# First layer's projection chunks in another order, with gates, decays, latent norms and rotary keys beside them

## The chip, the cores and the metric

One core of one Trainium2 chip runs the whole program in one launch. The metric is the device time of one execution in microseconds, here the median of three runs.

## What is computed

Two layers of a hybrid backbone over 5 tiles of 128 tokens (tile 0 is a context, tiles 1 to 4 the latent tokens), model width 1024. The first (even) layer, cut to the part that the change touches and shortened (the two scan directions and the cached context are left out):

```
qa, ka, va, ra, glf, glb, cq, ckv_raw, kr = split_cols(h @ w_in, EVEN_SPLIT)
la = log_sigmoid(low @ w_up + b_up) / 16
q_dec, k_intra = q * exp(cumsum(la)), k * exp(-cumsum(la))
k_state = k * exp(sum(la) - cumsum(la))
o = tril(q_dec @ k_intra.T) @ v + q_dec @ state
oa = rms_norm(o, g_go) * silu(ra)
c_kv = rms_norm(ckv_raw, g_ckv);  qb = rms_norm(cq, g_cq) @ w_uq
k = rms_norm(concat(c_kv @ w_uk, kr), g_kn)
out = concat(oa, ob) @ w_out
```

Here low is glf or glb, and the sums run over chunks of 64 tokens; k gets its rotary part and goes to the attention that gives ob. An expert stage (PEER, dense over 128 experts for the latent tokens) follows in each layer and takes most of the time.

## The kernel before, in words

The program is written by hand for each engine: one instruction list for TensorE (PE), VectorE (DVE), ScalarE (ACT), GpSimdE (POOL, which issues DMAs) and SyncE (SP, which issues DMAs). Engines meet through semaphores, and each engine takes its list strictly in order. `give` and `link` also make the issuing engine wait for its own instruction.

PSUM results go through two rings of two banks each. `open_d` takes the next bank of the ring that DVE empties, `open_a` of the one that ACT empties; each waits until the bank's last but one user has been copied out. `pair` is a third ring, of two pairs of banks. `copied()` waits until both rings are empty.

`project` (L447 on PE) multiplies the transposed tokens hT with the input weights, chunk by chunk (`EVEN_CHUNKS`, L60), five token tiles per chunk, eight matmuls over the 1024 rows per tile. A chunk's weights lie in slot 0 or 1 of `ring`; SP loads a chunk when the one two before it is done. DVE copies the even-numbered tiles out, ACT the others; the chunk with the `ra` columns (R0) goes to ACT alone, with Silu. On DVE, between the copies, stand 64 dot products (`later_dots`, L1570 to 1584) that make modulation vectors for later; POOL loads their weights into two halves of `gate`, four dots to a half, the next load when four are done. `later_mods` ends them.

`gla` (PE from L464, ACT from L1012, DVE from L1640) starts when every projection tile is copied out. PE transposes the 32 gate columns (L470), multiplies them with w_gu tile by tile (L474); DVE makes z = -|gate| and la = min(gate, 0)/16 (L1655 to 1657); ACT takes Exp (L1024) and Ln (L1025) of z; DVE adds it to la (L1649). Only two z buffers exist, in the idle memory of hT, where la lies too. Ahead of that ACT squares and sums the latents (L1018) and takes a root (L1019).

`decays(t)` multiplies la by triangular matrices (cum and rest, L482) and by an indicator (ind, L488, into the third bank use, so behind the copy of cum), and ACT takes four Exps (L1030 to 1035). `decayed(t)` on DVE (L1671) scales queries and keys. Then comes a loop over the tiles: decays of the next tile, two groups of transposes (L503), whose halves DVE (L1678, qdT) and ACT copy out, scores (L511), state updates (L520), masks (L1684), products (L529, copied by L1697). DVE also scales two latents per tile in the loop (`latents`, L1760) and does `key_ropes` (L1768 to 1781) in tile 3. The scan over the chunk states and the latent attention (`mla`) follow.

Of the kernel before, what the change touches and what calls it, by code (L numbers as in the profile page):

```python
# [15 lines left out]
P = 128  # L16
D = 1024
KD = D // P
NT = 5
# [40 lines left out]
EVEN_CHUNKS = [(0, 512), (512, 512), (1024, 512), (1536, 512), (2048, 96)]  # L60
# [14 lines left out]
def build_program(nc, a):  # L75

    ctx = ExitStack()
    with ctx:
# [51 lines left out]
        def views(base, *sizes):  # L130
# [20 lines left out]
        la, exps = idle[:, 0:NT * 512].rearrange("p (t n) -> p t n", t=NT), [  # L151
            (eb, en, es), tuple(idle[:, NT * 512 + 512 * i:NT * 512 + 512 * i + 512] for i in range(3))]
        zb = [idle[:, NT * 512 + 1536 + 512 * i:NT * 512 + 2048 + 512 * i] for i in range(2)]
# [6 lines left out]
        s_in = spare[:, 7680:8192].rearrange("p (d n) -> p d n", d=2)  # L160
        decay = sb("decay", [P, NT, 2, 2, 2])
# [164 lines left out]
        units = [(qt, v) for qt in range(NT) for v in range(2)]  # L326

# [25 lines left out]
        def _(pe):  # L353
# [96 lines left out]
            def project(chunks):  # L450
                copied()
                for n, (_, w) in enumerate(chunks):
                    weights = slot()[:, 0:KD * w].rearrange("p (k n) -> p k n", k=KD)
                    for t in range(NT):
                        to_d = (n * NT + t) % 2 == 0 and n != 2
                        out = open_d() if to_d else open_a()
                        for k in range(KD):
                            last = mm(out[:, 0:w], hT[:, k, P * t:P * (t + 1)], weights[:, k, :],  # L458
                                      start=(k == 0), stop=(k == KD - 1))
                        last.then_inc(sem["d_full" if to_d else "a_full"], 1)  # L460
                    slot_done()
                mark(("proj", layer[0]))

            def gla():  # L464
                copied()
                pe.wait_ge(sem["wgu_in"], 16)
                for tiles in ((0, 1, 2, 3), (4,)):
                    out = open_d()
                    for i, t in enumerate(tiles):
                        last = tr(out[0:32, P * i:P * (i + 1)], pe_[:, t, GL0:GL0 + 32], ident)  # L470
                    last.then_inc(sem["d_full"], 1)
                pe.wait_ge(sem["d_free"], me.n["d_full"])
                for t in range(NT):
                    mm(open_d()[:, :], glT[0:33, P * t:P * (t + 1)], wgu[0:33, :],  # L474
                       start=True, stop=True).then_inc(sem["d_full"], 1)

                def decays(t):
                    pe.wait_ge(*me.due("la_ready"))
                    for mats in (cum, rest):
                        out = open_a()  # L480
                        for d in range(2):
                            last = mm(out[:, 256 * d:256 * d + 256], mats[d], la[:, t, 256 * d:256 * d + 256],  # L482
                                      start=True, stop=True)
                        last.then_inc(sem["a_full"], 1)
                    out = open_a()
                    for d in range(2):
                        for q in range(2):
                            last = mm(out[:, 4 * d + 2 * q:4 * d + 2 * q + 2],  # L488
                                      la[:, t, 256 * d + P * q:256 * d + P * (q + 1)], ind, start=True, stop=True)
                    last.then_inc(sem["a_full"], 1)  # L490
                    mark(("exps", t))

                decays(0)
# [418 lines left out]
            for l in range(LAYERS):  # L912
# [7 lines left out]
                if l == 0:  # L920
                    project(EVEN_CHUNKS)
# [11 lines left out]
        def _(act):  # L933
# [73 lines left out]
            def project(chunks, dst):  # L1007
                for n, (at, w) in enumerate(chunks):
                    for t in range(NT):
                        if not ((n * NT + t) % 2 == 0 and n != 2):  # L1010
                            copy_a(dst[:, t, at:at + w], w, ACT.Silu if at == R0 and dst is pe_ else ACT.Copy)

            def gla():
                me.after("d_free", marks[("proj", 0)]["d_full"])
                eps = const[:, C_EPS:C_EPS + 1]
                for n, at in enumerate((CKV0, CQ0)):
                    for t in range(NT):
                        link(do(latent_junk, pe_[:, t, at:at + 256], ACT.Square, accum_out=stat[:, 50 + NT * n + t:51 + NT * n + t]))  # L1018
                give(do(stat[:, 50:60], stat[:, 50:60], ACT.Sqrt, bias=eps, scale=1.0 / 256), "std_ready")  # L1019
                for t in range(NT):  # L1020

                    act.wait_ge(*me.due("z_part"))
                    z = zb[t % 2]
                    link(do(z, z, ACT.Exp, scale=-1.0))  # L1024
                    give(do(z, z, ACT.Ln, bias=1.0), "z_exp")  # L1025

                def decays(t):
                    eb, en, es = exps[t % 2]
                    out = take_a()
                    do(eb, out[:, :], ACT.Exp)  # L1030
                    give(do(en, out[:, :], ACT.Exp, scale=-1.0), "a_free")
                    out = take_a()
                    give(do(es, out[:, :], ACT.Exp), "a_free")
                    out = take_a()
                    give(do(decay[:, t].rearrange("p d q c -> p (d q c)"), out[:, 0:8], ACT.Exp), "a_free")

# [1337 lines left out]
```

## Time and profile before

| | us |
|---|---|
| median of 3 runs | 4310.19 (4310.11 to 4310.89) |
| the profiled execution | 4308.15 |
| its span, first to last instruction | 4306.3 |
| PE busy in the span | 4119.6 (96%) |
| DVE busy | 3078.8 (71%) |
| ACT busy | 1261.1 (29%) |

All rows are of the profiled execution, and times are microseconds from the start of its span. A granted clock of 1.00 is TensorE's full 2.4 GHz, 0.50 is 1.2 GHz. An fp32 matmul is two records of TensorE. "Idle before" is the time in which the engine stood still in front of an instruction, with what released it.

### The profile page before, as it was taken

The numbers are of one execution on the slowest core, as the hardware profiler recorded it, in microseconds if no ns is written. First come the engines' busy times: TensorE is split into PE (matmuls) and PEld (weight loads), VectorE is DVE, ScalarE is ACT, GpSimd is POOL, SyncE is SP. The second block draws the span as 40 slices with busy tenths as digits, with TensorE's granted clock in tenths as the row PEclk, the third lists the DMA queues.
The fourth block names the chain that finished last, engine by engine and source line by source line (L and its number), as shares of the span: only waits on it lengthen the run. The fifth ranks groups of instructions, "written<-read, shape, count | busy, mean of one in ns | idle before, by whom it ended". The sixth has DMA issues, their size and how long they took to land.

```text
span 4306.3 us, 54915 instructions
## 1 busy us (share of the span) xinstructions
PE 4119.6 (96%) x19723; PEld 3305.3 (77%) x19723; DVE 3078.8 (71%) x6284; ACT 1261.1 (29%) x1728; POOL 881.3 (20%) x573
## 2 busy tenths in 40 slices
PE   7976999999999999999999798999999999999999
PEld 2454648988888888888886566898888888888887
DVE  3556636998888868888874454998888885666665
ACT  2042323223333333222222123222333333222221
POOL 0000000002222213333341000000222223444442
PEclk9977999999999999999999799999999999999999
DMA  6410013336889989999982111334888889777775
GB/s 231 156 27 20 1 39 108 113 104 225 295 292 301 299 283 372 337 337 336 340 303 86 38 40 59 108 113 133 293 295 302 289 282 338 290 288 288 288 287 185
DMA packets 315107, 917.22 MB, mean 213 GB/s; under 512 B 21230, under 2 KB 152334, under 8 KB 274504
## 3 DMA queue, kind: packets, MB, share of 16 engines
q1 hardware_dynamic: 235080, 616.23, 41.4%
q0 software_dynamic: 78928, 294.90, 18.8%
q10 hardware_dynamic: 944, 4.17, 0.3%
q8 instruction: 80, 1.31, 0.1%
q14 instruction: 75, 0.61, 0.0%
HBM read 777.78 MB, written 137.43 MB: 213 GB/s over the span
## 4 chain that ended last, share of the span: by engine, by line
PE 89%; DVE 7%; ACT 1%; DMA 1%; issue 1%; POOL 0%; DVEq 0%; ACTq 0%; POOLq 0%
PE bank L893 16%; PE pair L893 16%; PE pair L822 16%; PE bank L822 15%; PE bank L458 5%; PE bank L808 5%; PE bank L791 3%; PE bank L874 3%; PE pair L874 3%; PE pair L842 1%; PE bank L403 1%; PE bank L672 1%; DMA hT<-in_rows_v,vecs 1%; PE pair L747 1%; DMA const<-in_const 1%
## 5 line engine op out<-in xcount | busy, mean ns | idle before, releaser
L1497 POOL DMA_INDIRECT hT<-in_rows_v,vecs x256 | 549.4, 2146 | 783.4 <-DVE hT L2140 767.3
L1946 DVE TENSOR_TENSOR u_lo<-ring,u_hi 128x1024 fp32r<-128x1024 f32 x256 | 312.6, 1222 | 231.7 <-ACT u_hi L1144 229.1
L1497 POOL DMA_INDIRECT ring<-in_rows_u,vecs x192 | 214.2, 1116 | 1267.6 <-DVE vecs L2085 696.8
L822 PE MATMUL pair<-h_hi,u_hi 128*128 128x512 f32 x1024 | 406.3, 397 | 3.8 <-DVE u_lo L1946 3.8
L822 PE MATMUL bank<-h_hi,u_hi 128*128 128x512 f32 x1024 | 406.4, 397 | 2.4 <-DVE u_lo L1946 2.4
L1158 ACT ACTIVATE act_hi<-arena 128x1024 fp32r<-128x1024 f32 x128 | 129.0, 1052 | 945.6 <-PE pair L893 924.9
L822 PE MATMUL pair<-h_lo,u_hi 128*128 128x512 f32 x1024 | 399.7, 390 | 0.0
L893 PE MATMUL bank<-v_hi,act_hi 128*128 128x512 f32 x1024 | 398.6, 389 | 1.1 <-DVE v_lo L2016 1.1
L822 PE MATMUL pair<-h_hi,u_lo 128*128 128x512 f32 x1024 | 399.5, 390 | 0.0
L822 PE MATMUL bank<-h_lo,u_hi 128*128 128x512 f32 x1024 | 399.2, 390 | 0.0
L822 PE MATMUL bank<-h_hi,u_lo 128*128 128x512 f32 x1024 | 398.7, 389 | 0.0
L893 PE MATMUL bank<-v_lo,act_hi 128*128 128x512 f32 x1024 | 398.4, 389 | 0.0
L893 PE MATMUL bank<-v_hi,act_lo 128*128 128x512 f32 x1024 | 398.3, 389 | 0.0
L893 PE MATMUL pair<-v_hi,act_lo 128*128 128x512 f32 x1024 | 398.3, 389 | 0.0
L893 PE MATMUL pair<-v_hi,act_hi 128*128 128x512 f32 x1024 | 398.3, 389 | 0.0
L893 PE MATMUL pair<-v_lo,act_hi 128*128 128x512 f32 x1024 | 398.3, 389 | 0.0
L2010 DVE TENSOR_TENSOR act_lo<-arena,act_hi 128x1024 fp32r<-128x1024 f32 x128 | 151.1, 1222 | 314.3 <-ACT act_hi L1158 314.3
L2140 DVE SCALAR_TENSOR_TENSOR hT<-hT,vecs 128x1024 f32<-128x1024 f32 x256 | 327.6, 1280 | 26.5 <-issue 15.2
L2112 DVE TENSOR_SCALAR arena<-const,arena 128x128 f32<-128x128 f32 x1024 | 306.3, 370 | 4.2
L1144 ACT ACTIVATE u_hi<-ring 128x1024 fp32r<-128x1024 f32 x256 | 269.9, 1054 | 73.1 <-DMA ring<-in_peer_u 72.9
L2016 DVE TENSOR_TENSOR v_lo<-ring,v_hi 128x2048 fp32r<-128x2048 f32 x124 | 283.3, 2284 | 0.0
L458 PE MATMUL bank<-ring,hT 128*128 128x512 f32 (+2 forms) x640 | 232.7, 526 | 3.7 <-DVE hT L1612 3.7
(346 smaller groups left out, 7800.0 us busy)
## 6 DMA issues: line engine op xcount, KB each, us to landing
ring<-in_peer_u SPq DMA_DIRECT2D x256, 512.0 KB, 4.5
ring<-in_peer_v SPq DMA_DIRECT2D x124, 1024.0 KB, 6.4
spilled<-gate SPq DMA_DIRECT2D x128, 512.0 KB, 5.5
routing<-arena SPq DMA_DIRECT2D x32, 2048.0 KB, 13.6
arena<-routing SPq DMA_DIRECT2D x64, 1024.0 KB, 8.1
arena<-spilled SPq DMA_DIRECT2D x64, 1024.0 KB, 5.1
gate<-in_w_next SPq DMA_DIRECT2D x24, 1024.0 KB, 7.1
gate<-in_w_later POOLq DMA_DIRECT2D x16, 1024.0 KB, 5.2
```

The lines of the kernel that those rows point to most:

```text
L458: last = mm(out[:, 0:w], hT[:, k, P * t:P * (t + 1)], weights[:, k, :], start=(k == 0), stop=(k == KD - 1))
L808: last = mm(query_bank(g, half)[:, 0:w], R(wq[g % 2][:, P * k:P * (k + 1)]), R(h[:, k, at:at + w]), start=(k == 0 and i == 0), stop=(k == ...
L822: last = mm(unit_banks[b], R(u[b][:, P * k:P * (k + 1)]), R(h[:, k, P:T]), start=(k == 0 and i == 0), stop=(k == KD - 1 and i == 2))
L874: last = mm(onehot_banks[e][:, P * q:P * (q + 1)], hots[:, e, 0, q, :], hots[:, e, 1, q, :], start=True, stop=True)
L893: last = mm(value_banks[m], R(w[b][:, j, P * t:P * (t + 1)]), R(v[b][:, D * j + 512 * half:D * j + 512 * half + 512]), start=(first and j ...
L1144: do(R(u_hi[b][:, :]), u_raw[b], ACT.Copy).then_inc(sem["u_led"], 1)
L1497: pool.indirect_dma_start(rows[k % 4], None, a[f"{table}{l}"], bass.IndirectOffsetOnAxis(ap=row_idx[:, k:k + 1], axis=0)).then_inc(sem[f"r ...
L1946: tt(R(u_lo[b][:, :]), u_raw[b], u_hi[b][:, :], ALU.subtract).then_inc(sem["u_split"], 1)
L2010: tt(R(act_lo[b][:, rows, :]), act_in[:, rows, :], act_hi[b][:, rows, :], ALU.subtract).then_inc(sem["act_ready"], 1)
L2016: tt(R(v_lo[b][:, part]), raw[:, part], v_hi[b][:, part], ALU.subtract).then_inc(sem["v_split"], 1)
L2112: ts(hots[:, e, 0, q, :], iota, cols[:, b, 0, at + q:at + q + 1], cols[:, b, 2, at + q:at + q + 1], ALU.is_equal, ALU.mult)
L2140: stt(row_acc, v_rows[k], row_scale[:, b, k:k + 1], row_acc, ALU.mult, ALU.add).then_inc(sem["row_used"], 1)
```

## The change

The 96 columns of the gates and rotary keys become the first chunk, the latents (CQ, CKV) the second; then come queries with keys, values, and R0 last. `project` gets a function `beside(n, t)` that each engine calls after chunk n's tile t, and `gla` starts with its tile loop:

- PE: the gate transposes after tile (1,0), a gate matmul after each of (1,2), (1,3), (1,4), (2,0), (2,1), and decays(0) after (3,2).
- ACT: latent sums and the root at (2,1) and (2,2); at (2,4) five Exps, then five Lns; decays(0) at (3,2).
- DVE: gate columns at (1,0); z and la behind each gate matmul; the ten latent scalings at (2,4) and (3,0); la's last step for all tiles at (3,1); key ropes at (3,3); decayed(0) at (4,0). The 64 dots are dealt out by a list, `dots_beside`: none in the first chunk, 27 of them from (3,3) on.
- la and five z buffers move from hT's memory, which the chunks still read, into ring slots 2 and 3.

```diff
-EVEN_CHUNKS = [(0, 512), (512, 512), (1024, 512), (1536, 512), (2048, 96)]
+EVEN_CHUNKS = [(2048, 96), (1536, 512), (0, 512), (512, 512), (1024, 512)]
...
+        la, zs = (spare[:, at:at + 2560].rearrange("p (t n) -> p t n", t=NT) for at in (2560, 5120))
...
+        gate_tile_behind = {(1, 2): 0, (1, 3): 1, (1, 4): 2, (2, 0): 3, (2, 1): 4}
+        dots_beside = [0] * 5 + [4, 3, 3, 3, 3] + [3, 3, 3, 3, 3] + [2, 2, 2, 2, 3] + [5, 5, 4, 4, 4]
...
-                        to_d = (n * NT + t) % 2 == 0 and n != 2
+                        to_d = (n * NT + t) % 2 == 0 and at != R0
```

On PE:

```diff
+            def beside_even(n, t):
+                if (n, t) == (1, 0):
+                    pe.wait_ge(sem["d_free"], marks[("low", 0)]["d_full"])
+                    pe.wait_ge(sem["a_free"], marks[("low", 0)]["a_full"])
+                    for tiles in ((0, 1, 2, 3), (4,)):
+                        out = open_d()
+                        for i, u in enumerate(tiles):
+                            last = tr(out[0:32, P * i:P * (i + 1)], pe_[:, u, GL0:GL0 + 32], ident)
+                        last.then_inc(sem["d_full"], 1)
...
+                if (n, t) in gate_tile_behind:
+                    u = gate_tile_behind[(n, t)]
+                    if u == 0:
+                        pe.wait_ge(sem["wgu_in"], 16)
+                        pe.wait_ge(sem["d_free"], low_turned[0])
+                    mm(open_d()[:, :], glT[0:33, P * u:P * (u + 1)], wgu[0:33, :],
+                       start=True, stop=True).then_inc(sem["d_full"], 1)
+                if (n, t) == (3, 2):
+                    decays(0)
```

On ACT:

```diff
+            def beside_even(n, t):
+                if (n, t) == (2, 1):
+                    act.wait_ge(sem["d_free"], marks[("latents", 0)]["d_full"])
+                    latent_sums(0, CKV0)
+                if (n, t) == (2, 2):
+                    latent_sums(1, CQ0)
+                    eps = const[:, C_EPS:C_EPS + 1]
+                    give(do(stat[:, 50:60], stat[:, 50:60], ACT.Sqrt, bias=eps, scale=1.0 / 256), "std_ready")
+                if (n, t) == (2, 4):
+                    for u in range(NT):
+                        act.wait_ge(*me.due("z_part"))
+                        ins = do(zs[:, u], zs[:, u], ACT.Exp, scale=-1.0)
+                    link(ins)
+                    for u in range(NT):
+                        give(do(zs[:, u], zs[:, u], ACT.Ln, bias=1.0), "z_exp")
+                if (n, t) == (3, 2):
+                    decays(0)
```

On DVE:

```diff
+            def beside_even(n, t):
+                if (n, t) == (1, 0):
+                    link(V.memset(attT.rearrange("p r d q n -> p (r d q n)"), 0.0))
+                    link(V.memset(glT[32:33, :], 1.0))
...
+                if (n, t) in gate_tile_behind:
+                    u = gate_tile_behind[(n, t)]
+                    out = take_d()
+                    link(ts(zs[:, u], out[:, :], -1.0, None, ALU.mult))
+                    give(tt(zs[:, u], zs[:, u], out[:, :], ALU.max), "z_part")
+                    give(ts(la[:, u], out[:, :], 0.0, 1.0 / 16.0, ALU.min, ALU.mult), "d_free")
+                if (n, t) == (2, 4):
+                    inverse_root(stat[:, 50:60])
+                if (n, t) in ((2, 4), (3, 0)):
+                    latents(n - 2)
+                if (n, t) == (3, 1):
+                    for u in range(NT):
+                        dve.wait_ge(*me.due("z_exp"))
+                        give(stt(la[:, u], zs[:, u], -1.0 / 16.0, la[:, u], ALU.mult, ALU.add), "la_ready")
+                if (n, t) == (3, 3):
+                    key_ropes()
+                if (n, t) == (4, 0):
+                    decayed(0)
+                i = n * NT + t
+                later_dots(sum(dots_beside[:i]), sum(dots_beside[:i + 1]))
+                if (n, t) == (4, NT - 1):
+                    later_mods()
```

## Rows read from the trace of the kernel before

**Rows 1.** Windows by stage: stretch, length, busy us (instructions) per engine, clock, DMA.
```profile
71.81:218.33 146.52, 146.50 (x400) 69.81 (x400) 84.25 (x137) 11.15 (x18) 7.40 (x14) 1.00 0.41 147
218.33:254.78 36.45, 20.94 (x47) 11.63 (x48) 19.00 (x31) 30.63 (x50) 5.69 (x8) 0.58 0.25 58
254.78:313.55 58.77, 48.21 (x412) 42.93 (x413) 36.47 (x75) 8.74 (x18) 0.00 (x0) 0.82 0.01 1
```

**Rows 2.** Chain of waits in order of time, 209 to 320: start, us, piece.
```profile
208.98 9.35 PE bank L458 x81
...
247.94 1.87 PE bank L488 x8
...
270.08 0.70 DVE ring L1678
...
290.50 0.70 DVE ring L1678
...
303.29 0.70 DVE ring L1678
...
313.55 0.70 DVE arena L1697
```

**Rows 3.** Groups by line, 218.3 to 314: busy us, mean ns, then idle before.
```profile
L1024 ACT ACT_TABLE_LOAD x5 | 6.4, 1283 | 0.4 <-DVE hT L1656 0.3
...
L1024 ACT ACTIVATE hT<-hT 128x512 f32<-128x512 f32 x5 | 3.1, 630 | 0.1
...
L1655 DVE TENSOR_SCALAR hT<-bank 128x512 f32<-128x512 f32 x5 | 3.5, 691 | 2.4 <-PE bank L474 2.2
...
L1760 DVE SCALAR_TENSOR_TENSOR arena<-arena,stat,vecs 128x256 f32<-128x256 f32 x10 | 4.8, 485 | 0.4
...
L474 PE MATMUL bank<-arena 33*128 33x512 f32 x10 | 10.0, 1121 | 5.6 <-DVE arena L1645 3.0 <-DVE hT L1657 2.5
...
L470 PE MATMUL bank<-const,arena 128*32 128x128 f32 x5 | 0.7, 275 | 0.4 <-DVE arena L1635 0.4
```

**Rows 4.** Timeline, 262 to 400: start, us, instruction, [idle before <- releaser].
```profile
276.37 1.89 PE L482 MATMUL bank<-hT,const 128*128 128x256 f32 x8
...
278.64 1.05 PE L488 MATMUL bank<-const,hT 128*128 128x2 f32 x8 [0.37 <-ACT hT L1031]
...
283.20 1.44 DVE L1684 COPY_PREDICATED arena<-const,pair 128x256 f32<-128x256 uint32 x4 [1.18 <-PE pair L511]
...
294.90 2.05 PE L529 MATMUL bank<-arena 128*128 128x128 f32 x16
...
296.26 1.89 DVE L1671 SCALAR_TENSOR_TENSOR arena<-arena 128x512 f32<-128x512 f32 x3
298.19 0.49 DVE L1768 TENSOR_TENSOR arena<-arena 128x320 f32<-128x320 f32 x1
...
302.31 0.22 DVE L1781 TENSOR_TENSOR vecs<-vecs 128x64 f32<-128x64 f32 x1
...
304.04 3.09 PE L511 MATMUL pair<-ring,arena 64*128 64x128 f32 x16 [4.73 <-DVE ring L1678]
```

**Rows 5.** Groups by line and shape, projections, 71.8 to 218.3.
```profile
L458 PE MATMUL bank<-ring,hT 128*128 128x512 f32 x320 | 137.6, 592 | 2.1 <-DVE hT L1612 2.1
...
L458 PE MATMUL bank<-ring,hT 128*128 128x96 f32 x80 | 9.1, 275 | 0.0
...
L1580 DVE CUSTOM_DVE_ANT_0 row_junk<-gate,cond_row 128x1024 bf16<-128x1024 f32 x32 | 39.2, 1225 | 8.8 <-DMA gate<-in_w_later 4.8 <-issue 3.1
```

**Rows 6.** Timeline of the dots on DVE, 140 to 175.
```profile
145.47 1.22 DVE L1580 CUSTOM_DVE_ANT_0 row_junk<-gate,cond_row 128x1024 bf16<-128x1024 f32 x1 [0.66 <-DMA gate<-in_w_later]
...
152.86 1.23 DVE L1580 CUSTOM_DVE_ANT_0 row_junk<-gate,cond_row 128x1024 bf16<-128x1024 f32 x1 [2.36 <-DMA gate<-in_w_later]
...
169.33 1.23 DVE L1580 CUSTOM_DVE_ANT_0 row_junk<-gate,cond_row 128x1024 bf16<-128x1024 f32 x1 [0.90 <-DMA gate<-in_w_later]
```

**Rows 7.** Window of 2 us while the key ropes run.
```profile
302.00:304.00 2.00, 0.00 (x0) 0.00 (x0) 1.88 (x4) 0.00 (x0) 0.00 (x0) 0.71 0.00 0
```

More of the change, by code:

```diff
@@ L460, in project @@
                         last.then_inc(sem["d_full" if to_d else "a_full"], 1)
+                        if n == 0 and t == NT - 1:
+                            mark(("low", layer[0]))
+                        if n == 1 and t == NT - 1:
+                            mark(("latents", layer[0]))
+                        beside(n, t)
                     slot_done()
                 mark(("proj", layer[0]))
[L464 to L484, printed above, removed]
@@ L485, in decays @@
+            def decays(t):
+                pe.wait_ge(*me.due("la_ready"))
+                for mats in (cum, rest):
                     out = open_a()
                     for d in range(2):
-                        for q in range(2):
-                            last = mm(out[:, 4 * d + 2 * q:4 * d + 2 * q + 2],
-                                      la[:, t, 256 * d + P * q:256 * d + P * (q + 1)], ind, start=True, stop=True)
+                        last = mm(out[:, 256 * d:256 * d + 256], mats[d], la[:, t, 256 * d:256 * d + 256],
+                                  start=True, stop=True)
@@ L490, in decays @@
                     last.then_inc(sem["a_full"], 1)
-                    mark(("exps", t))
-                decays(0)
+                out = open_a()
+                for d in range(2):
+                    for q in range(2):
+                        last = mm(out[:, 4 * d + 2 * q:4 * d + 2 * q + 2],
+                                  la[:, t, 256 * d + P * q:256 * d + P * (q + 1)], ind, start=True, stop=True)
+                last.then_inc(sem["a_full"], 1)
+                mark(("exps", t))
+            low_turned = [0]
@@ L494, in gla @@
+            def gla():
                 for t in range(NT):
@@ L1005, in second_norm, with project @@
                         evac_norm(1, t - 2)
-            def project(chunks, dst):
+            def project(chunks, dst, beside=lambda n, t: None):
                 for n, (at, w) in enumerate(chunks):
                     for t in range(NT):
-                        if not ((n * NT + t) % 2 == 0 and n != 2):
+                        if not ((n * NT + t) % 2 == 0 and at != R0):
                             copy_a(dst[:, t, at:at + w], w, ACT.Silu if at == R0 and dst is pe_ else ACT.Copy)
-            def gla():
[L1014 to L1035, printed above, removed]
-                decays(0)
@@ new lines, in project, with latent_sums, decays @@
+                        beside(n, t)
+            def latent_sums(n, at):
+                for t in range(NT):
+                    link(do(latent_junk, pe_[:, t, at:at + 256], ACT.Square, accum_out=stat[:, 50 + NT * n + t:51 + NT * n + t]))
+            def decays(t):
+                eb, en, es = exps[t % 2]
+                out = take_a()
+                do(eb, out[:, :], ACT.Exp)
+                give(do(en, out[:, :], ACT.Exp, scale=-1.0), "a_free")
+                out = take_a()
+                give(do(es, out[:, :], ACT.Exp), "a_free")
+                out = take_a()
+                give(do(decay[:, t].rearrange("p d q c -> p (d q c)"), out[:, 0:8], ACT.Exp), "a_free")
@@ L1674, in gla @@
-                decayed(0)
                 for t in range(NT):
```

77 lines of the change are left out of this document (27 added, 50 removed).

## The prediction

> **What bounds the kernel now.** I read the windows by stage first [rows 1]. In the projections (71.81 to 218.33) TensorE is busy 146.50 of 146.52 us at granted clock 1.00, with DVE busy 84.25 and ACT 11.15. In the next 36.45 us it is busy 20.94 at a mean clock of 0.58, while ACT is busy 30.63; in the five GLA tiles after that, 48.21 of 58.77 at 0.82. So two stages of 95 us lie between a bound stage and the rest, and little of them is matmul at full speed.
>
> The chain of waits says why [rows 2]: the last projection matmul ends at 218.33, the next long PE piece is L488 at 247.94. Between them the groups by line [rows 3] show five Exp, each behind a table load of 1283 ns, and as many Ln between them in the same way; tile by tile, because two z buffers allow no batch. Then the tile loop: qdT's copy (L1678) starts at 270.08 and 290.50, two periods apart, so 10.21 each. The last tile is late: the key ropes run on DVE from 298.19 to 302.53, PE waits 4.73 for L1678 and its clock has fallen [rows 4]; the loop's last copy starts at 313.55 [rows 2].
>
> Everything behind 313.55 (scan, MLA, the expert stages) waits for that copy or for things equally late, so I let it move rigidly. Its weights do not hold it: each load is issued when the chunk two before it ends, and for w_mla that is the fourth chunk, now as then, some 30 us or more before its first use.
>
> **Reordered chunks, removed work.** The same 200 matmuls run in another order, 25 tiles: 137.6/20 = 6.88 us for a 512-wide one, 9.1/5 = 1.8 for a 96-wide one [rows 5]. The 96-wide chunk now comes first and takes the small load; the next 2 MB load has been issued at the same time as now and is needed 9 us later. Nothing is removed from PE, DVE or the DMA queues; ACT loses six of twelve table loads. The split of tiles between DVE and ACT stays at ten and fifteen, and the second layer's chunk order keeps its split (its third chunk also starts at column 1024).
>
> **What PE gets beside the chunks.** Five transposes: 0.7 [rows 3]. Five gate matmuls: two records each, at full clock like the 512-column records of the projections (137.6/320 = 0.43), so 0.86 x 5 = 4.3; at the half clock of now they took 10.0 [rows 3], the other bound. decays(0) after the third tile of the fourth chunk: cum and rest 1.89, ind 1.05 [rows 4], but ind needs the bank that cum filled, and ACT must first load Exp's table (Ln was last) and do two Exps: 0.95 + 0.2 + 1.28 + 2 x 0.6 + 0.1, then 1.05, so 4.7; bounds 2.9 without the wait, and 6.4 at half clock (cum twice its 0.95, ind 1.87 [rows 2]). Sum 9.7, between 7.9 and 17.1; I stay by the full-clock rows, since the chunks around run at 1.00. The projections end at 218.33 + 9.7 = **228.0**.
>
> **DVE and ACT beside the chunks.** ACT's five Exps and five Lns with one load each: 2 x 1.28 + 10 x 0.65 = 9.1 against 19.4. They start when the fourth tile of the third chunk (2,3) is copied, and the results are needed three tiles (20.6 us) later, on DVE at (3,1) (chunk and tile counted from 0); covered. If that cover were gone, decays(0) would stall PE one for one. Three instructions per gate tile on DVE (3 x 0.69), three dots (L1580; twelve start between 152.86 and 169.33 with 1.33 of waits among them [rows 6], so 1.27 each) and a copy of 0.69 make 6.6 in a tile that PE takes 6.9 to 7.7 for, and two d banks stand between the engines; so PE doesn't wait for DVE while chunks 1 to 3 run. The ten latent scalings (0.485 each) go to (2,4) and (3,0), where DVE has 6.9 a tile for 2.7 + 0.7 + 3.8.
>
> The end is tight. From (3,3)'s end DVE no longer takes any d tile, and nothing paces it: copy 0.9, key ropes 4.4, decayed(0) 1.9 [rows 4], 27 dots x 1.27 = 34.3, waits for weights, later_mods (three small instructions) some 0.75. Queued behind all that on DVE is tile 0's qdT copy, for which PE waits. In a run of dots without pause at 140 to 170 the buffers were waited for four times, 0.66 first, 0.90 last, 2.36 the longest, 4.35 in sum [rows 6]; with seven buffers of four dots I take 4.35 (bounds 0 and 7 x 2.36 = 16.5). DVE is done 46.6 us after (3,3) ends; PE ends the chunks 6 x 6.88 = 41.3 after it. So DVE is free at 228.0 + 5.3.
>
> PE's own side: decays(1) behind the last tile, with a table load (Silu was last): 0.95 + 0.2 + 1.28 + 1.2 + 0.1 + 1.05 = 4.8, then half of a tile's transposes, 0.6: 5.4. The two meet; qdT of tile 0 starts at 228.0 + 5.4 = **233.4**.
>
> **The tiles.** Three periods of 10.21 give 264.0 for tile 3. The latent scalings leave the loop at no gain: DVE idles 1.18 before its predicated copy for PE's L511 in any case [rows 4]. The key ropes leave it at a gain: tile 3's qdT at 290.50, decayed(4) ends at 298.15 (296.26 + 1.89), then L1697's copy 0.69, so tile 4's qdT could start at 298.9, 8.4 after tile 3's instead of 12.8. From qdT to the last copy a tile at full clock needs 294.90 + 2.05 - 290.50 = 6.45, and 0.1; tile 4 took 10.26 at half clock. The last copy starts at 264.0 + 8.4 + 6.55 = **279.0** against 313.55: 34.6 us less.
>
> The profiled execution took 4308.15 (span 4306.3), the median is 4310.19, 2.04 more; 4308.15 - 34.6 = 4273.5, and on the median's scale **4275.6**.
>
> **A rule weighed against the rows.** A table load is 1283 ns in the rows, and the five Exps behind their loads stand idle only 0.1 us in all [rows 3]. The Trainium skill's page "ScalarE: Activation LUTs", section "What ACT_TABLE_LOAD costs", gives every switch of sets about 2.66 us, with a drain as long as the load. Here that would add 1.38 twice, at decays(0) and at decays(1), and the sum would be 4278.4; the rows show no such second part, so I keep 1.28.
>
> **Rivals.** *The dots end last.* If every buffer in the unpaced run is as late as the worst row (2.36), DVE is free 12 us later than counted, and PE waits in front of tile 0: 4275.6 + 11.9 = 4287.5. For it: w_mla's 2 MB is loaded in just that stretch, and 27 dots lie behind (3,3). Against: only one of the waits in the trace is that long. Chance 0.12.
>
> *The clock falls at a short new stall.* PE idles nearly 2 us before ind, at (3,2) and again behind the last tile. In the trace it fell in 302 to 304, with PE idle from 299.3 [rows 7], and tile 4 then took 10.26 instead of 6.45. If it falls once: 3.8 more, 4279.4. The Trainium skill's page "TensorE: Matmul & The Clock Gate", section "HAM oscillation — how this bites in real kernels", says that waits between bursts of matmuls bring the half clock back; the row agrees for a longer wait than these. Against: it fell about 3 us or more into that idle stretch of 4.73, and these stalls are shorter. Chance 0.10.
>
> *The gates don't hide.* If ACT or DVE is a tile late, decays(0) waits for la_ready with the rest of the chunks queued behind it on PE: up to 6.9, so 4282.5. In the extreme the change merely moves the serial stretch in front of the last chunks and does not do what it says. For it: it is a chain of five hand-overs in a fixed order. Against: slack of about 5 us by the sums above. Chance 0.06.
>
> *Slower.* The clock falls at (3,2)'s stall and stays at 1.2 GHz under the dense matmuls behind it. Seven tiles follow; each costs 6.88 more, 48 us, so 4275.6 + 48 = 4324. It decides from five tiles on (34.4). For it: the gate stretch ran at 0.58 on average for 36 us [rows 1]. Against: there PE was busy little more than half the time; under dense work the low clock that began at about 303 was over when the loop ended. Chance 0.02.
>
> **How the numbers follow.** The forecast has 0.70. The low end takes the PE additions at 8 and 4 us from clock phases in the stages behind: 4270. The high end reaches to nearly all of the rivals on the fast side: 4287. A measurement of this kernel tells about 0.2% (8.6 us) from no change. All fast cases lie beyond it: faster 0.96; a mixture of the rivals that leaves under 8.6 us, 0.02; slower 0.02.
>
> **What would show it.** In the profile after: L458 spread over about 156 us with the gate matmuls between at 0.43 a record; six ACT table loads instead of twelve up to the loop; the first qdT about 5 us behind the last projection matmul; periods of 10.2 and one of 8.4; tile 4 at clock 1.00. It would be wrong if DVE's dots run far beyond the chunks' end, if PE idles in front of gate tiles or decays(0), or if the stages behind the scan get longer by as much.

## The result and the profile after

The changed kernel takes 4290.69 us (median of five runs, 4280.69 to 4292.80) against 4310.89 for the kernel before, taken beside it: a ratio of 0.9946, 95% interval [0.9935, 0.9957]. The same kernel, taken twice more on other occasions, gave 0.9953 [0.9939, 0.9966] and 0.9955 [0.9941, 0.9969]. So it is faster, by some 20 us, where 34.6 were forecast; 4290.7 lies outside the forecast's range of 4270 to 4287.

The profiled execution was the shortest of its five (4280.69, span 4278.8). Its windows by stage, to be held against [rows 1]: projections, the hand-over up to tile 0's qdT copy, the five tiles up to the last copy.

```profile
72.14:230.84 158.70, 156.47 (x432) 73.55 (x433) 108.98 (x183) 30.23 (x57) 7.43 (x14) 1.00 0.41 146
230.84:236.45 5.61, 4.11 (x23) 3.32 (x22) 3.28 (x9) 3.74 (x6) 2.29 (x3) 0.90 0.08 1
236.45:294.49 58.04, 50.56 (x407) 45.02 (x406) 27.43 (x52) 8.57 (x17) 3.42 (x6) 0.77 0.13 38
```

The stage of 36.45 us at clock 0.58 is gone: what it did lies in projections that are 12.2 us longer, and 5.61 us of hand-over are left. The five tiles take as long as before, 58.04 from the first qdT copy to the last copy where it was 57.56 ([rows 1] has 58.77, from 1.2 us ahead of that copy), at a mean clock of 0.77 where it was 0.83. The forecast had 45.6 for them. The windows tile by tile, each from one qdT copy to the next, the last one to the last copy:

```profile
236.45:251.75 15.30, 13.14 (x92) 11.42 (x90) 6.00 (x11) 2.41 (x5) 1.27 (x2) 0.70 0.15 2
251.75:266.22 14.47, 13.32 (x87) 12.14 (x88) 6.01 (x12) 2.51 (x6) 2.15 (x4) 0.65 0.37 146
266.22:276.43 10.21, 8.97 (x91) 7.84 (x89) 6.00 (x12) 2.46 (x5) 0.00 (x0) 1.00 0.00 0
276.43:284.91 8.48, 6.35 (x75) 5.59 (x73) 6.00 (x12) 0.60 (x1) 0.00 (x0) 1.00 0.01 2
284.91:294.49 9.58, 8.79 (x70) 8.03 (x69) 3.42 (x8) 0.60 (x1) 0.00 (x0) 0.64 0.01 2
```

Tiles 2 and 3 are the forecast to a tenth (10.21, 8.4). The steps of tiles 0, 1 and 4 took 5.1, 4.3 and 3.0 us more than forecast, at mean clocks of 0.70, 0.65 and 0.64 (0.70 is 60% of the time at the half clock). By the clock's own records it was at half from 235.4 to 245.6, from 252.4 to 262.7 and from 286.6 to 293.4. TensorE's waits in tile 0, and for comparison in front of tile 2's scores and in tile 4:

```profile
234.37 1.05 PE L482 MATMUL bank<-const,ring 128*128 128x2 f32 x8 [1.50 <-ACT hT L1041]
...
238.01 3.06 PE L529 MATMUL pair<-ring,arena 64*128 64x128 f32 x16 [0.84 <-ACT arena L967]
...
267.34 1.68 PE L529 MATMUL pair<-ring,arena 64*128 64x128 f32 x16 [0.79 <-DVE ring L1713]
...
284.14 1.09 PE L521 MATMUL bank<-const,arena 128*128 128x128 f32 x8 [1.27 <-DVE arena L1674]
```

The end of step 0 holds something else besides, in front of tile 1's qdT copy. The timeline of that place in another execution of the kernel (after_third):

```profile
250.37 0.60 ACT L1043 ACTIVATE arena<-bank 128x512 f32<-128x512 f32 x1
...
251.31 1.07 PE L521 MATMUL bank<-const,hT 128*128 128x128 f32 x8
255.21 0.18 ACT L1045 ACTIVATE decay<-bank 128x8 f32<-128x8 f32 x1 [4.24 <-remote]
255.28 0.69 DVE L1713 COPY ring<-bank 128x512 f32<-128x512 f32 x1 [6.24 <-remote]
...
256.11 1.19 PE L529 MATMUL pair<-ring,arena 64*128 64x128 f32 x4 [3.74 <-DVE ring L1713]
```

The decay needs only L482's result, there since 251.44, and the qdT copy the first half of the transposes, which all end at 252.38. Both engines start 2.9 us and more later, together, released by nothing on another engine ("remote"), and TensorE waits 3.74, where 0.79 is usual (tiles 2 and 3 of after, and tile 1 of gates_late). I call this the late start. The prediction did not have it.

The edits of the experiments shift line numbers by up to eleven. The table sets the kernels side by side. "End" is the start of the first matmul behind the projections; the steps are those of the windows above, so the late start lies in step 0; "copy" is the loop's last copy (313.55 before).

| kernel | end | steps of tiles 0 to 4 | copy | median us |
|---|---|---|---|---|
| forecast | 228.0 | 10.21 10.21 10.21 8.4 6.55 | 279.0 | 4275.6 |
| after | 230.84 | 15.30 14.47 10.21 8.48 9.58 | 294.49 | 4290.7 |
| after_again | 234.92 | 16.07 12.94 10.21 8.47 6.56 | 294.39 | 4290.2 |
| after_third | 232.28 | 17.77 14.04 10.21 8.47 10.79 | 298.79 | 4289.5 |
| ropes_back | 230.84 | 14.08 10.20 10.21 12.80 10.26 | 293.95 | 4289.9 |
| fill_tiles | 232.30 | 15.66 15.89 10.21 8.48 6.56 | 294.32 | 4291.3 |
| gates_late | 234.24 | 14.39 10.21 10.21 8.48 10.79 | 293.54 | 4287.3 |
| gates_runs | 234.44 | 14.48 10.20 10.21 8.47 9.57 | 292.59 | 4287.4 |
| fill_late | 234.13 | 10.23 10.20 10.21 8.47 6.56 | 285.02 | 4282.9 |
| fill_late_2 | 233.35 | 10.23 10.20 10.21 8.48 6.56 | 284.25 | 4282.0 |
| fill_late_ropes | 232.85 | 10.23 10.20 10.21 12.79 10.17 | 291.67 | 4289.6 |
| fill_start | 230.82 | 10.23 10.20 10.21 8.48 6.56 | 281.72 | 4279.6 |

### The profile page after: what moved, and what is told of

Same layout as the page of the kernel before. It is cut to its first block, busy times and chain, and to the rows that moved or that the text cites. A ratio compares the mean times of both kernels' runs of the same rounds, so it can differ in the third digit from the quotient of the medians.

```text
span 4278.8 us, 54903 instructions
## 1 busy us (share of the span) xinstructions
PE 4107.7 (96%) x19723; PEld 3295.5 (77%) x19723; DVE 3078.3 (72%) x6284; ACT 1253.2 (29%) x1722; POOL 885.3 (21%) x573
## 4 chain that ended last, share of the span: by engine, by line
PE 90%; DVE 7%; issue 1%; DMA 1%; ACT 1%; POOL 0%; DVEq 0%; ACTq 0%; POOLq 0%
PE bank L911 16%; PE pair L911 16%; PE pair L840 16%; PE bank L840 16%; PE bank L460 5%; PE bank L826 5%; PE bank L809 3%; PE bank L892 3%; PE pair L892 3%; PE pair L860 1%; PE bank L405 1%; PE pair L765 1%; DMA const<-in_const 1%; PE pair L826 1%; PE bank L625 1%
## 5 line engine op out<-in xcount | busy, mean ns | idle before, releaser
L1976 DVE TENSOR_TENSOR u_lo<-ring,u_hi 128x1024 fp32r<-128x1024 f32 x256 | 312.5, 1222 | 230.8 <-ACT u_hi L1174 228.1
```

What stands on the lines that cost most here:

```text
L1976: tt(R(u_lo[b][:, :]), u_raw[b], u_hi[b][:, :], ALU.subtract).then_inc(sem["u_split"], 1)
```

## The experiments

### after_again and fill_tiles: is it the clock?

after_again is the kernel unchanged. fill_tiles gives TensorE dummy matmuls, into a bank that is free, where it waits in the loop:

```diff
+            def fill(*widths):
+                for w_ in widths:
+                    mm(pair[:, 0, 0:w_], ident, const[:, C_ROPE:C_ROPE + w_], start=True, stop=True)
...
                     last.then_inc(sem["a_full"], 1)
+                if t == 1:
+                    fill(512, 256)
                 out = open_a()
...
+                    if t == NT - 1:
+                        fill(512)
                     pe.wait_ge(*me.due("exps_mul"))
...
+                    fill(256)
                     copied()
                     out = open_s()
```

> The changed kernel as it is. Clock theory: its five times spread over some 10 us (4281 to 4293), as the low-clock stretches of the tile loop and of the latent attention fall differently; in the trace the loop's last copy (L1729) lies within 294 +- 6 us and its lateness against 279 is made of tiles at half clock. Hand-over theory: the spread comes from DMA waits of the dots or of the weights, the loop's last copy lies at 294 with the clock where it was, and slower executions show longer idle times, not lower clock.

> The changed kernel with idle TensorE time of the tile loop filled by matmuls whose result nobody reads (768 columns before decays(1)'s indicator, 256 before each tile's scores, 512 before the last tile's transposes). Clock theory: the clock stays at 1.00 from 231 to the scan, the loop's last copy starts at about 282 instead of 294.5 and the median falls by some 10 us, to about 4280. Hand-over theory: the filling adds 0 to 3 us and the last copy stays at 294 or later.

after_again: 4290.17 (4284.88 to 4292.55). Its last copy (294.39) lies where the clock theory put it, with tiles 0 and 1 at mean clocks of 0.68 and 0.74 (tile 4 kept 1.00 without a fill); a part of the lateness is the late start, which neither theory had. fill_tiles: 4291.31 (4285.61 to 4293.33), no gain. But its trace is not that of after. Tile 0 runs at the full clock (the first score matmuls, L538 there and L529 in after, take 1.68 where they took 3.06), and so does tile 4; what they give is lost to the late start, which now makes TensorE wait 6.03 in the middle of tile 1's transposes, and to the half clock behind it (step 1: 15.89). From fill_tiles' timeline:

```profile
247.01 0.63 PE L529 MATMUL bank<-const,hT 128*128 128x128 f32 x4
253.02 0.60 ACT L1052 ACTIVATE arena<-bank 128x512 f32<-128x512 f32 x1 [6.97 <-remote]
253.18 0.69 DVE L1722 COPY ring<-bank 128x512 f32<-128x512 f32 x1 [7.25 <-remote]
...
253.67 1.11 PE L529 MATMUL bank<-const,hT 128*128 128x128 f32 x4 [6.03 <-ACT arena L1052]
```

So fills can hold the clock, and the time cannot follow while the late start stands. Two causes lie in a row, and curing the clock alone shows nothing in the time.

### gates_late and gates_runs: what starts late?

In after, POOL issues gates_out at 234 us, as soon as the dots are done: four transfers of 4 KB, each read as 1024 single numbers. They have all landed only 16 to 18 us after the last is issued, beside tiles 0 and 1. In before they lay in the gate stage, where TensorE was busy 57% of the time [rows 1], and no instruction packet was under way beside them: the DMA view of before from 219 to 242 us has this queue alone (number of packets, MB, share of 16 engines), and the next packet of kind "instruction" starts at 258.68.

```profile
q0 software_dynamic: 246, 0.49, 15.9%
```

gates_late moves them with gates_back behind the first turned weights of the latent attention (about 400 us); gates_runs leaves them in place and reads runs of 32 bytes; its gates thereby hold other numbers.

```diff
             pool.wait_ge(sem["now_ready"], 1)
-            gates_out(0)
-            gates_back()
             pool.wait_ge(sem["ctx_state"], 1)
...
+            pool.wait_ge(sem["turn_ready"], 1)
+            gates_out(0)
+            gates_back()
             for l in range(LAYERS):
```

```diff
-                        pool.dma_start(gate_rows[c, s].rearrange("(k p) -> p k", p=P), next_col[:, at:at + KD, c],
+                        pool.dma_start(gate_rows[c, s].rearrange("(p k) -> p k", p=P),
+                                       next_col.rearrange("p a c -> p (a c)")[:, 2 * at + KD * c:2 * at + KD * c + KD],
```

> The kernel after with one move: POOL's gates_out and gates_back (the eight transfers that carry the later gates through DRAM, from 234 us on) wait until the first turned weights of the latent attention (about 400 us). In the traces of after (profiled twice) and of fill_tiles ACT's third Exp and decay and DVE's qdT copy of tile 1 start 1.5 to 6 us late while these element-wise transfers are out, and the one instruction packet of queue q8 that lands at 241 to 245 us has been under way for 10 to 11.6 us, where in before it took 1.3 us. Theory (these transfers hold up the engines' instruction packets): the packet takes 1 to 3 us, tile 1 has no idle of over 0.9 us before L529, tile 0 stays at half clock, so 4283 to 4288 against 4290.2 for after. Rival (the late start in tile 1 has another cause, and the packets only happen to lie there): the idle stays and the time is 4289 to 4291. Second rival (the packets are held up wherever the transfers lie): tile 1 is mended and a new stall of 2 to 6 us stands at 400 to 420 us, 4289 to 4291.

> The kernel after with gates_out in its old place and of the same bytes, but reading each partition's eight numbers as one run of 32 bytes where after reads single numbers of 4 bytes (128 pieces for each transfer where there were 1024); the gates of both layers thereby take other numbers, so the output differs in value. If it is the many small pieces that hold up the instruction packets, the four transfers take 3 to 6 us together where they took 16, the packet of q8 takes under 4 us, tile 1 has no idle of over 0.9 us before L529, and the time is that of gates_late, 4283 to 4288. If it is the place and not the pieces: 4289 to 4291, idle as in after.

In both traces the late start is gone: TensorE waits 0.79 in front of tile 1's L529, step 0 is 14.39 and 14.48, which is the half clock alone, and step 1, in which the clock had fallen in after, 10.21 and 10.20. Steps 0 and 1 of gates_late, as windows:

```profile
239.46:253.85 14.39, 13.18 (x90) 11.77 (x89) 6.00 (x11) 2.46 (x5) 0.00 (x0) 0.64 0.01 2
253.85:264.05 10.20, 8.96 (x91) 7.83 (x89) 6.00 (x11) 2.46 (x5) 0.00 (x0) 1.00 0.01 2
```

By these two, the late start cost after 0.9 in step 0 and, through the clock, 4.3 in step 1. POOL's timeline of after_third and then of gates_runs shows how long the transfers were out (the idle time in front of L1487 and of L1488):

```profile
235.39 3.55 POOL L1478 DMA_DIRECT2D gate_rows<-next_col  x4 [10.38 <-DVE next_col L1621]
257.15 2.15 POOL L1487 DMA_DIRECT2D gate<-gate_rows  x4 [18.20 <-DMA gate_rows<-next_col]
```

```profile
237.36 2.14 POOL L1478 DMA_DIRECT2D gate_rows<-next_col  x4 [10.36 <-DVE next_col L1622]
240.91 2.15 POOL L1488 DMA_DIRECT2D gate<-gate_rows  x4 [1.41 <-DMA gate_rows<-next_col]
```

The DMA view of 240 to 245 us (queue and kind: packets, MB, share of 16 engines) has one instruction packet in each; first after_third, then gates_late, then gates_runs:

```profile
q8 instruction: 1, 0.02, 15.7%
```

```profile
q8 instruction: 1, 0.02, 1.1%
```

```profile
q8 instruction: 1, 0.02, 1.4%
```

A share of 15.7% of 16 engines over 5 us is 12.6 us for one packet of 16 KB; without the small pieces beside it 0.9 and 1.1. (The stretched packet starts at 241 to 245 us and ends at 252.8 to 255.6; the expectation has it landing at 241 to 245. The 1.3 that it has for before is a packet at 258.68, after the transfers.) That the small pieces cause the late start is shown twice, by their place and by their size. That the engines stood still for want of those instruction packets is the likely way, and only argued: no view names what an engine waits for when it says "remote". For it: in all seven traces in which engines stood like this (the four with the late start, and three below), they start again within 1.3 us of the end of a stretched packet of q8 or q14. But a stretched packet is not enough: one was under way for 7.3 us in ropes_back (to 248.98), 8.1 in gates_late and 8.5 in fill_late, and nothing stood. In gates_late the pieces lie at 401 to 421 us; a packet of queue q14 there took 8.1 us (10.1% of the same measure), but the longest wait of TensorE between 402 and 420 is 0.44: so the packet is held up there too, and in this trace it stops nobody. The second rival is half right here, and more than that in the kernels below.

The times are 4287.31 (4277.59 to 4288.69; ratio 0.9939 [0.9925, 0.9952]) and 4287.39 (0.9939 [0.9924, 0.9955]): some 3 us under after by medians that were not taken side by side, with intervals that overlap. What is left is the clock: it falls in tiles 0 and 4 in both.

### fill_late, fill_late_2 and after_third: both causes cured

The move of gates_late, the fills of fill_tiles, and one more of 768 columns for the wait inside decays(0):

```diff
-                if t == 1:
+                if t < 2:
+                    fill(512, 256)
```

> gates_late with the fills of fill_tiles (dummy matmuls of 768 columns before the third matmul group of decays(1), of 256 before each tile's scores, of 512 before the last tile's transposes) and one more of 768 columns inside decays(0), where TensorE stalls 1.5 us between dense projections. If the missing 15 us of the forecast are the clock in the tile loop plus the late start in tile 1, all five tiles run at the full clock, the last tile's copy lands at 281 to 284 us (279.0 forecast, 294.5 in after) and the kernel takes 4277 to 4282. If what the loop wins is waited out behind it (scan, gated norm, latent attention), the copy lands there and the time is 4287 to 4291. If the late start has another cause the copy lands at 288 to 292 as in fill_tiles and the time is 4288 to 4291.

> fill_late once more, unchanged, now beside after: 4280 to 4285, that is 5 to 10 us under after, if what the tile loop wins stays won; within 2 us of after if the 4282.9 of the first time came from the chip and not from the kernel.

> The kernel after, unchanged, beside the three below on one chip: 4287 to 4292 by every theory.

The windows of fill_late, from copy to copy as above:

```profile
239.35:249.58 10.23, 9.38 (x92) 8.09 (x91) 6.00 (x12) 2.46 (x5) 0.00 (x0) 1.00 0.01 2
249.58:259.78 10.20, 9.40 (x92) 8.10 (x91) 5.99 (x11) 2.46 (x5) 0.00 (x0) 1.00 0.01 2
259.78:269.99 10.21, 9.40 (x93) 8.11 (x91) 6.00 (x11) 2.46 (x5) 0.00 (x0) 1.00 0.01 2
269.99:278.46 8.47, 7.63 (x79) 6.07 (x77) 6.00 (x11) 0.60 (x1) 0.00 (x0) 1.00 0.00 0
278.46:285.02 6.56, 6.13 (x73) 5.39 (x71) 3.41 (x7) 0.60 (x1) 0.00 (x0) 1.00 0.01 2
```

Clock 1.00 in all five, 45.67 us where 45.6 were forecast. The copy lands at 285.0 only because the projections ended late here, at 234.1; below. fill_late takes 4282.88 (4278.51 to 4285.37, 0.9931 [0.9917, 0.9944]), fill_late_2 4281.99 (4278.25 to 4284.04). Beside the latter on one chip the unchanged kernel (after_third) took 4289.46 (4288.10 to 4296.14): 7.5 us, and no run of the one reaches into the other. The 285.0 and the 4282.9 of fill_late lie just outside the first expectation (281 to 284, 4277 to 4282), by the late end of the projections; the rest of it holds, and most of what the loop wins stays won.

But not all of it: in their new place the moved transfers stop engines again, in three of the five traces with moved gates. From fill_late_ropes (next section), its timeline and its DMA view of 405 to 410 us:

```profile
417.86 1.23 ACT L976 ACTIVATE arena<-bank 128x512 f32<-128x512 f32 x2 [5.08 <-remote]
...
418.60 0.66 PE L626 MATMUL bank<-const,arena 128*128 128x128 f32 x2 [5.11 <-ACT arena L976]
```

```profile
q14 instruction: 1, 0.01, 13.6%
```

That packet took 10.9 us. In fill_late_2 TensorE waits 2.39 at 412.28, in fill_start 2.04 at 409.02 (put down to nothing that the profile shows), each beside such a packet, and the clock falls at all three. Two groups of transposes of the latent attention lie 33.9 us apart in ropes_back and gates_late (first matmuls at 416.32 and 450.24 in ropes_back) and 34.0 in fill_late, but 38.7 in fill_late_2, 41.6 in fill_late_ropes and 38.8 in fill_start. So 4.8 to 7.7 us of what these three win in the loop is lost some 125 us later. Whether the longer runs of gates_runs together with the fills would keep it was not tried.

### ropes_back and fill_late_ropes: what moving the key ropes is worth

Both put the key ropes back into the loop, behind tile 3's decayed; the first in after, the second in fill_late.

```diff
-                if (n, t) == (3, 3):
-                    key_ropes()
...
                         decayed(t + 1)
+                    if t == 3:
+                        key_ropes()
                     out = take_d()
```

> The changed kernel with the key ropes back in tile 3 of the loop. By the sum of the prediction (4.4 us of DVE work in front of tile 4, and tile 4 at half clock): 4 to 8 us slower than the changed kernel. If tile 4 falls to half clock anyway, 4.4 alone. If the ropes were hidden in the loop, 0.

> fill_late with the key ropes put back into the tile loop (behind tile 3's decayed, as in ropes_back, where it cost nothing). They are 4.3 us of VectorE in after (190.6 to 195.0 us). Theory (they were free in ropes_back only because half-clock matmuls hid them): at the full clock TensorE waits 3.5 to 4.5 us for tile 4's qdT copy, the clock may then fall for that tile, the loop ends 4 to 8 us later than in fill_late and the time is 4286 to 4291. Rival (VectorE has room for them in any case): loop's end within 1 us of fill_late's, 4281 to 4285.

ropes_back: 4289.91 (0.9956 [0.9941, 0.9971]), the same as after. Its last copy starts at 293.95, although TensorE waits 4.73 for tile 4's qdT. Its gates went out 3.5 us earlier (230.69; the dots had no ropes ahead of them), and it has no late start: steps 0 and 1 are as in gates_late, and pay for the ropes. fill_late_ropes: 4289.60 (4287.38 to 4292.38), 7.6 us above fill_late_2 on the same chip. From its timeline:

```profile
281.50 0.69 DVE L1721 COPY ring<-bank 128x512 f32<-128x512 f32 x1
...
282.25 3.09 PE L538 MATMUL pair<-ring,arena 64*128 64x128 f32 x16 [4.30 <-DVE ring L1721]
...
285.27 2.89 PE L547 MATMUL pair<-arena 64*64 64x128 f32 x32
```

A wait of 4.30, and behind it L538 takes 3.09 where it takes 1.68 at the full clock: tile 3's step is 4.3 longer, tile 4's 3.6. So in the loop the key ropes are worth 7.9 us, where the forecast has 4.4 + 3.7, once the loop is held by nothing else. The 7.6 of the medians is no second proof: 2.9 of it can come from the longer stop at 418 us. In after the gain of the ropes was there and was taken up by the late start and the clock.

### batch_only and before_fill: one part alone

batch_only is before with five z buffers in place of two, the five Exps in a row and then the five Lns; nothing moves beside the chunks.

```diff
+        zs = spare[:, 5120:7680].rearrange("p (t n) -> p t n", t=NT)
...
-                    link(do(z, z, ACT.Exp, scale=-1.0))
-                    give(do(z, z, ACT.Ln, bias=1.0), "z_exp")
+                    ins = do(zs[:, t], zs[:, t], ACT.Exp, scale=-1.0)
+                link(ins)
+                for t in range(NT):
+                    give(do(zs[:, t], zs[:, t], ACT.Ln, bias=1.0), "z_exp")
```

> The kernel before with five z buffers and the five Exps before the five Lns, everything else in its old place and order. Eight table loads of 1.28 us fewer: if these loads are what bounds the gate stretch, 9 to 12 us faster than before; if the DVE and PE steps between them are, 0 to 4.

4303.94 (0.9985 [0.9976, 0.9995]), 5.6 us less than before, between the two expectations. Eight table loads of 1.283 go, 10.3 us; the loop's last copy comes 6.8 us earlier (306.77). The rest is lost to waits for DVE: ACT stands 4.9 us among its five Exps for DVE's z (0.20, 1.58, 1.54 and 1.57), and TensorE 4.97 for la in front of decays(0).

before_fill is before with fills alone: 6 of 512 columns inside decays(0), and those of fill_tiles.

> The kernel before, nothing of the change, with fills alone: 6 dummy matmuls of 512 columns in the 9.5 us that TensorE waits inside decays(0), and the fills of fill_tiles. In before the granted clock is at half for 254.8 to 264.6 us and 302.8 to 312.5 us of the tile loop. If dense matmuls at half clock are what these two stretches cost, the loop's last copy comes 8 to 10 us earlier (304 to 306 against 313.55) and the time is 4300 to 4303. If the tiles are held by ACT and DVE and not by the clock: 4309 to 4312.

4301.66 (0.9978 [0.9967, 0.9989]): the time came in the range of the first theory, its place did not. Step 0 is 10.25 where it was 14.10, but the first qdT copy comes 1.1 later, step 3 is 12.79 as before, and tile 4 is at half as before (9.98, was 10.26), so the last copy starts at 310.48, 3.1 earlier and not 8 to 10:

```profile
299.77 0.69 DVE L1706 COPY arena<-bank 128x512 f32<-128x512 f32 x1
300.50 0.69 DVE L1687 COPY ring<-bank 128x512 f32<-128x512 f32 x1
...
301.25 3.09 PE L520 MATMUL pair<-ring,arena 64*128 64x128 f32 x16 [4.29 <-DVE ring L1687]
```

The fills mend tile 0 alone; TensorE still waits for DVE's ropes (4.29, was 4.73), and the clock falls behind that wait. More came in the latent attention, where this execution was 6 us quicker, and some 3 of that were lost again in the second layer; from one trace this is no property of the edit.

### fill_start: the clock at the head of the projections

fill_late with two fills of 512 columns at the start of the projections, where TensorE waits 2 us for the last turned tile.

```diff
             def project(chunks, beside=lambda n, t: None):
+                fill(512, 512)
                 copied()
```

> fill_late with two dummy matmuls of 512 columns more at the start of the projections, where TensorE waits 2.0 us for the last turned tile. In fill_late's trace the clock is at half from about 72 us on, and the first 96 matmuls (the 96-wide chunk with the first 512-wide ones) take 19.2 us where they took 16.1 in after. If the 2 us wait is what the clock falls for, they take 16.1 us, and the time is 4279 to 4281. If the fall follows from the short waits before it (0.46 each between the transposes), nothing changes: 4282 to 4285.

4279.61 (4275.74 to 4282.90; 0.9931 [0.9917, 0.9944]) against 4281.99 for fill_late_2: the lowest median of all kernels here, but the runs overlap, so the fill itself is unproven. Its trace has the quick start of the first 96 matmuls:

```profile
72.12 16.07 PE L465 MATMUL bank<-ring,hT 128*128 128x96 f32 x96 [0.43 <-DVE hT L1653]
```

Without this fill the same piece took 16.07 in after, fill_tiles, ropes_back and after_third, 17.7 in four other traces and 19.2 in fill_late and gates_late. One trace does not tell the fill from the draw. It does show the forecast's loop behind an end of 230.82: last copy at 281.72, 31.8 before that of before.

## Why the prediction was wrong, step by step

**The step that failed is the clock of the tiles.** The forecast gave all five the full clock, and put "the clock falls at a short new stall" aside with a chance of 0.10, once, for 3.8 us, because the one fall it knew had come 3 us into a wait of 4.73 [rows 4, 7]. In after TensorE waited 1.50 before L482, at the end of the hand-over, and 0.84 before L529 in tile 0, and the clock fell there, behind the late start, and in tile 4. It cost some 4.2 in step 0 (gates_late, against 10.21), 4.3 in step 1 and 3.0 in step 4. Filled waits end it (fill_late, fill_late_2, fill_start: 10.23 and 6.56): tile 0 fell in six of six traces of the changed loop without a fill in it, and not behind these waits in any of five with one. The rival had the place and nearly the size ("again behind the last tile", 3.8 against 4.2); what failed is that it was to come seldom, and once. The rows gave a hint: the loop of before ran at 0.82 [rows 1], and it was tiles 0 and 4 that were at half, as they were in after, while tiles 1 to 3 ran at 0.98 to 1.00. I had put that down to the stage ahead of the loop and to the ropes, and with both gone these two tiles still had waits of 1.50 and 1.27. The Trainium skill's page "TensorE: Matmul & The Clock Gate", section "HAM oscillation — how this bites in real kernels", says that waits between groups of matmuls bring the half clock back. The prediction held the trace to agree for longer waits only; these traces show it behind a wait of 1.5 us.

**A step was missing: what the moved transfers do to their new neighbours.** gates_out was treated as POOL's affair, and only the dots before it were costed. It moved from a stage in which TensorE was half idle and no instruction packet was under way to a place beside the tiles, and there it holds up ACT and DVE: TensorE waited 1.73 (after), 2.02 (after_again), 3.74 (after_third) and 6.03 (fill_tiles) where 0.79 is usual. This mechanism is in none of the rivals.

**The projections are 12.2 longer, not 9.7.** From the groups by line and shape in the projections of after, against [rows 3, 5]:

```profile
L460 PE MATMUL bank<-ring,hT 128*128 128x512 f32 x320 | 139.4, 594 | 0.7 <-DVE arena L1684 0.7
...
L505 PE MATMUL bank<-arena 33*128 33x512 f32 x10 | 5.6, 641 | 0.0
...
L482 PE MATMUL bank<-const,ring 128*128 128x2 f32 x8 | 1.1, 254 | 1.5 <-ACT arena L1041 1.5
L497 PE MATMUL bank<-const,arena 128*32 128x128 f32 x5 | 0.7, 273 | 0.0
```

The gate matmuls take 5.6, not 4.3; a wait of 0.73 for the copy of the turned low-rank rows was not foreseen; the 512-wide matmuls grow by 1.8 in all, at the seams where another shape comes between. The transposes are the 0.7 forecast, and decays(0), from 178.23 to 182.69, is 4.5 (4.7). These sum to 13.3 with the overlaps at the seams counted twice. Beyond this single execution the end varies from 230.8 to 234.9: in six of eleven traces the first chunk started at the half clock, and the clock fell behind the wait of 1.50 inside decays(0) in four of seven traces without a fill there, in none of four with one. In the prediction's own sums the terms of decays(0) add up to 4.8 and not 4.7 (its upper bound to 6.55, not 6.4), and the delay in its first rival is 12.1 and not 11.9; none of this moves the forecast by more than a tenth.

**What held.** The hand-over took 5.61 (5.4). The dots did not end last: the last ends at 233.61 and later_mods at 234.29, 3.45 behind the projections (5.3), and DVE then idled 2.16 in front of the qdT copy. The gates hid: nothing waits for la_ready. The table loads went from 13 to 7, six fewer; the one in the hand-over lasts 1.28, and its Exp starts 0.02 behind it, in ACT's timeline of after:

```profile
231.94 1.28 ACT L1040 ACT_TABLE_LOAD   x1 [0.25 <-PE bank L476]
233.24 0.60 ACT L1040 ACTIVATE hT<-bank 128x512 f32<-128x512 f32 x1
```

The idle time ahead of the load is 0.25. The 2.66 that the Trainium skill's page "ScalarE: Activation LUTs", section "What ACT_TABLE_LOAD costs", gives for a switch of sets is not what a switch costs here. The periods of 10.21, 8.4 and 6.55 are right wherever the clock is full.

**The account.** For the profiled execution, forecast to measured: projections 2.8, hand-over 0.2, tile 0 5.1, tile 1 4.3, tile 4 3.0 and 0.1 between, together the 15.5 from 279.0 to 294.5. "The rest is rigid" holds only to some us: with 19.1 won at the last copy this execution had won 26.8 at the last matmul, after_again 17.3 with 19.2, after_third 13.7 with 14.8, fill_late 24.6 with 28.5. The difference lies where stretches of half clock fall differently, between 400 and 565 us and in the second layer from 2280 us on. The three executions of the unchanged kernel thus gained 26.8, 17.3 and 13.7, and the gains of their medians, 19 to 22, lie among them. That the profiled execution came within 7.2 of its forecast (4280.69, 4273.5) with a loop 15.5 late is luck: it won some 7 us between 400 and 565, which the other two did not. Cured of both causes and on the best start (fill_start), the kernel is 4.0 above the forecast; its projections end 2.8 late, and the moved transfers take 4.9 from it at 409.

**Which case came.** None of the rivals as written. The gain was lost in the loop, to a clock that fell two or three times and not once, and to a transfer that found new neighbours. Slower was right to have 0.02: in the dense projections the half clock was over after 6.8 us at most.

## What to carry to other kernels

A stage that runs below the full clock is not costed by its periods at the full clock until its own waits are gone: list every wait of TensorE of a microsecond or more that will stand in the new stage, and take the stage at the clock that the old one had. Of every step that is moved, ask of its small transfers beside what they will now run; a transfer of single numbers can stop engines that never read it. Putting it elsewhere can put the harm elsewhere; longer pieces took it away, in the one trace that has them. When an expected gain is missing and two things stand in its way, curing one alone shows little: fill_tiles gained nothing, gates_late some 3 us, both together 7.5.

## What the runs showed of the hardware

Four transfers of 4 KB in pieces of 4 bytes, all landed 16 to 18 us behind the last issue, stretched an instruction packet of 16 KB (q8) from about 1 us to 7.3 to 12.5, and one of 8 KB (q14) from 0.3 to 0.7 us to as much as 10.9. Beside them ACT or DVE stood for up to 7 us in seven traces; in three others a packet was stretched and nothing stood. In pieces of 32 bytes the four had landed 1.41 us behind POOL's last issue, the packet took 1.1 us and nothing stood (one trace). A wait of TensorE of 1.5 us between dense stretches was enough for the granted clock to fall to half, but not each time: four times of seven at the same place. Dummy matmuls in such waits lengthened no step of the loop by more than 0.02 us over 10.21 and kept the clock at 1.00 in all five tiles, three traces of three.
